# Low parts of the second block's key and value weight halves: subtraction moved from GpSimd to VectorE

## The diff under test

On GpSimd `lo_upto` now stops at half 15 (`e_end` is 16), and its two calls for halves 16 to 23 are gone. On VectorE `hi_upto` makes, for a half of 16 or more, the low part straight behind its cast. The subtraction's operands and output are the same, and so are all places from which `hi_upto` is called.

```diff
@@ GpSimd
         def lo_upto(n):
 
-            while lo_n[0] < min(n, N_HALVES):
+            while lo_n[0] < min(n, e_end):
...
         lo_upto(E[-1]["end"])
         rsqrt(1, 0)
         rsqrt(1, 1)
-        lo_upto(E[-1]["end"] + 1)
         rsqrt(1, 2)
-        lo_upto(N_HALVES)
@@ VectorE
         def lo_upto(n):
 
+            if n > e_end:
+                lo_n[0] = max(lo_n[0], e_end)
             while lo_n[0] < n:
                 h = lo_n[0]
                 w = ncols_of[h]
...
                 hi_n[0] += 1
+                if h >= e_end:
+                    lo_upto(h + 1)
```

## What the kernel has to compute

```python
h = rmsnorm(x, norm_mix_g[l])
proj = h @ w_in[l]
(ml_q, ml_k, ml_v, ml_o, ml_i, ml_f,
 sc_b, sc_c, sc_u,
 sb_q, sb_k, sb_v,
 g_ml, g_sc, g_sb) = jnp.split(proj, offsets, axis=-1)
...
y_sb = stick_breaking(sb_q..., sb_k..., sb_v...)
...
x = x + merged @ w_out[l]
h2 = rmsnorm(x, norm_mlp_g[l])
x = x + jnp.square(jax.nn.relu(h2 @ w_up[l])) @ w_down[l]
```

## The kernel as it stood

| what | us |
|---|---|
| median of 3 runs (lowest, highest) | 745.92 (745.25, 746.79) |
| the profiled execution, device time | 748.42 |
| its slowest core's span (core 5); core 2; core 6, the shortest | 746.6; 746.1; 741.4 |
| TensorE, VectorE, ScalarE, GpSimd busy in that span | 690.4, 335.8, 230.0, 175.9 |

### Profiler output for the unedited kernel

The page is one execution under the profiler, slowest core; times in us unless marked ns, Lnnn a source line. Parts: engine busy times, 40 slices in busy tenths (PEclk is TensorE's granted clock), DMA queues, the critical chain, the costliest instruction groups (busy, mean ns, idle before and its releaser), DMA issues.

```text
span 746.6 us, 9513 instructions; the slowest of 8 cores (741.4 to 746.6 us)
## 1 busy us (share of the span) xinstructions
PE 690.4 (92%) x3884; PEld 429.0 (57%) x3884; DVE 335.8 (45%) x655; ACT 230.0 (31%) x410; POOL 175.9 (24%) x87
## 2 busy tenths in 40 slices
PE   1879999999998999999997999999999999899964
PEld 0457667777885667667555555555577567433311
DVE  6675996253787677763235141113220037610000
ACT  3524324333308787740123122111010146401000
POOL 2502631120129991025303122222020000000000
PEclk9999999999999999999999999999999999999999
DMA  8998333111340531049446759588893999999994
GB/s 256 322 289 285 128 115 112 57 56 59 112 112 21 165 114 44 1 159 312 150 170 181 230 170 293 174 283 275 245 326 125 305 298 330 340 321 309 342 322 150
DMA packets 52765, 150.38 MB, mean 201 GB/s; under 512 B 3945, under 2 KB 5481, under 8 KB 52722
## 3 DMA queue, kind: packets, MB, share of 16 engines
q1 hardware_dynamic: 44480, 134.63, 56.1%
q10 hardware_dynamic: 8242, 15.15, 6.6%
HBM read 145.03 MB, written 4.46 MB: 200 GB/s over the span
## 4 chain that ended last, share of the span: by engine, by line
PE 76%; issue 11%; DVE 6%; DMA 3%; ACT 3%; ACTq 1%; SPq 0%; POOLq 0%; POOL 0%; DVEq 0%
PE psum L775 33%; PE psum L1116 10%; PE psum L1016 4%; DMA raw<-in_ada_w 2%; PE psum L843 2%; PE psum L1008 2%; PE psum L1319 2%; PE psum L1059 2%; PE psum L992 2%; PE psum L982 2%; PE psum L1299 2%; PE psum L1346 1%; PE psum L1128 1%; PE psum L1184 1%; PE psum L1336 1%
## 5 line engine op out<-in xcount | busy, mean ns | idle before, releaser
L681 POOL TENSOR_TENSOR rstd<-stat,neg_half 128x1 f32<-128x1 f32 (+5 forms) x17 | 29.3, 1722 | 366.5 <-DVE stat L2060 223.8
L775 PE MATMUL psum<-w_hi,h_hi 128*128 128x512 f32 (+1 forms) x256 | 104.6, 408 | 1.8 <-DVE h_lo L2034 1.8
L775 PE MATMUL psum<-w_hi,h_lo 128*128 128x512 f32 (+1 forms) x256 | 100.0, 391 | 0.0
L775 PE MATMUL psum<-w_lo,h_hi 128*128 128x512 f32 (+1 forms) x256 | 99.9, 390 | 0.0
L670 POOL TENSOR_TENSOR w_lo<-raw,w_hi 128x2048 fp32r<-128x2048 f32 x11 | 51.0, 4643 | 122.6 <-DVE w_hi L1934 122.6
L775 PEld LDWEIGHTS psum<-w_hi,h_hi 128*128 128x128 f32 x256 | 48.1, 188 | 23.7 <-issue 10.9
L775 PEld LDWEIGHTS psum<-w_lo,h_hi 128*128 128x128 f32 x256 | 48.1, 188 | 10.4
L775 PEld LDWEIGHTS psum<-w_hi,h_lo 128*128 128x128 f32 x256 | 48.1, 188 | 10.2 <-issue 1.0
L2005 DVE TENSOR_SCALAR steps<-keys,thr 128x512 bf16<-128x512 f32 x112 | 52.5, 544 | 2.4 <-PE psum L843 2.4
L1116 PE MATMUL psum<-raw,h_own 128*64 128x512 f32 x208 | 49.2, 602 | 0.0
L696 POOL TENSOR_SCALAR steps<-keys,thr 128x512 bf16<-128x512 f32 x16 | 35.4, 2217 | 53.7 <-PE psum L843 46.6
(11 more groups left out here) (469 smaller groups left out, 1268.0 us busy)
## 6 DMA issues: line engine op xcount, KB each, us to landing
raw<-in_w_in SPq DMA_DIRECT2D x43, 1024.0 KB, 9.6
raw<-in_ada_w SPq DMA_DIRECT2D x12, 1024.0 KB, 16.7
raw<-in_w_out SPq DMA_DIRECT2D x7, 1024.0 KB, 7.3
slot_pe<-in_w_in SPq DMA_DIRECT2D x7, 1024.0 KB, 10.8
bias_scratch<-bias_out ACTq DMA_DIRECT2D x16, 256.0 KB, 4.5
raw<-in_w_sc_proj SPq DMA_DIRECT2D x4, 1024.0 KB, 10.5
bias<-bias_scratch ACTq DMA_DIRECT2D x12, 256.0 KB, 3.8
slot_h_end<-in_w_in SPq DMA_DIRECT2D x3, 1024.0 KB, 10.9
```

Source lines behind the costliest of these rows:

```text
L681: pool.tensor_tensor(rstd[:, a:a + n], stat[:, a:a + n], neg_half[:, 0:n], ALU.pow).then_inc(s("rstd_ready"), 1)
L775: last = pe.matmul(out, lhs, rhs, start=(i == 0 and k == 0 and a == 0), stop=(i == c["halves"] - 1 and k == HK - 1 and a == 2))
```

## Forecast, written ahead of the run

TensorE, busy for 92% of the span, was taken as the bound, with gains only where the chain leaves it. Add 1.4 plus issue block 0.5 gives 1.9 us, so 745.9 becomes 744.0 us; range 742.8 to 746.1.

## On the chip

The edit hardly moved the run time (-0.32%).

The changed kernel takes 743.56 us (median of 5 runs, 742.48 to 743.75), the kernel before 745.92 us (5 runs beside it, 744.59 to 746.99). The ratio is 0.9968, 95% interval 0.9953 to 0.9982: between 1.3 and 3.5 us faster. The forecast was 744.0 us.

A forecast was written before the change was run, and what follows sets the result against it.

The forecast's parts named there:

- The add: Third row tile's residual add on VectorE: falls from 2.73 to 0.69 us, less 0.62 us product delay; gain 1.4 us.
- The issue block: ScalarE's four DMA issues, read as waiting for SyncE's three loads to drain: 0.5 us gain, between zero and 0.87.
- Shorter on the cores where it is long: Sign of being right: ScalarE's block of four issues gets shorter on the cores where it is long.
- The other halves: VectorE's subtractions for halves 17 to 23: cost and gain nothing, at worst 0.3 us at half 17.
- some 3 us: Half 17: VectorE's subtraction ends some 3 us before the cast of `wif`, which waits for the constants.
- The way to the end: From 404 us the time is TensorE's; tail loads start with a half's end there, so the whole tail moves along.
- The sum: Whole path: 1.4 + 0.5 = 1.9 us gained, median 744.0 us; chance 0.40.
- The add alone: Rival: only the add gets faster, ScalarE's issue block keeps its 3.98 us; 744.5 us, chance 0.28.
- The block wholly short: Rival: ScalarE's whole issue block gets as short as on core 6 (3.15 us); about 743.5 us, chance 0.13.
- The gain eaten: Rival: ScalarE's block or the constants end at the same time as now; 745.9 us, chance 0.10.
- Slower: Rival: the add's 2.73 us are not GpSimd's doing, and VectorE's subtraction delays it; 746.5 us and more, chance 0.09.

The follow-up runs named there:

- the rest alone: Against the kernel before: VectorE subtracts the low parts of halves 17 to 23, GpSimd keeps half 16; 746.10 us against 746.49, ratio 0.9996.
- the repeat: The changed kernel run once more, unaltered, on the same chip as the other runs; 744.69 us against 746.82 for the kernel before, ratio 0.9966.
- half 16 alone: Against the kernel before: VectorE subtracts only the low part of half 16, GpSimd keeps halves 17 to 23; 745.05 us against 746.49, ratio 0.9975.
- Half 16 early: Changed kernel with half 16's cast and subtraction moved up behind the residual add of row tile 0; 742.25 us against 746.49 for the kernel before, 0.9943.
- the two half experiments: Against the kernel before, VectorE subtracts either half 16 only (745.05 us, 0.9975) or halves 17 to 23 only (746.10 us, 0.9996).
- the later GpSimd: Kernel before with GpSimd's subtraction for half 16 put behind its power for row tile 2; 747.99 us against 746.82, ratio 1.0013.
- loads late: SyncE's three loads wait until ScalarE's four issues are over: in the kernel before 743.75 us (0.9961), in the changed kernel 742.10 us (0.9929).
- subtraction later: Changed kernel with half 16's subtraction placed behind the diagonal of row tile 2; 742.47 us against 746.49 for the kernel before, 0.9939.
- issues early: Changed kernel with three of ScalarE's four issues put ahead of its square of row tile 2; 742.28 us against 746.82 for the kernel before, 0.9935.

## Afterwards

### Why the prediction was right, and where it was not

**The add.** The step held. It takes 0.69 us, and the subtraction 2.29 us. The term was 1.4 us and measured 1.51. The 0.1 us is an overlap that the working left out: the product's record starts at 391.65 us, before the subtraction's ends at 391.73.

One reading on the way was wrong. The prediction says of both cases that the product ahead of the stretched instruction reads one input from PSUM. Ahead of `conv_b` stands this one, in the kernel before, core 5:

```profile
517.95 0.68 DVE L2418 TENSOR_TENSOR conv_a<-sc_z,cols 128x512 f32<-128x512 f32 x1
```

It reads the same two tiles as `conv_b`, neither of them in PSUM, and isn't stretched; it started 0.16 us ahead of GpSimd's subtraction (518.11). That subtraction takes 4.97 us, where GpSimd's subtractions for halves 16 to 21 and 23 take 4.54 to 4.60: here GpSimd seems to be the one that waits. With the 0.06 us by which GpSimd was ahead of the diagonal above, both cases say that the one that starts later stands still.

**The issue block.** That the block's length comes from SyncE's loads held. That ScalarE waits for the three to drain did not: the block ends about when the first of them lands, 1.9 us and more ahead of the second. The size is not settled either. The term was 0.5 us. The mean of eight cores is 3.79 and 3.84 us in the two profiles with the subtraction of half 16 on GpSimd (before, and the rest alone), and 3.42, 3.55 and 3.66 in the three with it on VectorE (changed, its repeat, half 16 alone). That is 0.27 us less on average, and since single cores spread by some 0.6 us about these means, I estimate an uncertainty of 0.2 us: half of the forecast, and barely more than nothing. The slowest core of the profile got exactly 0.5 (3.98 to 3.48), but two others show how little one core says. ScalarE's last issue in the changed kernel, of core 0 and then of core 3:

```profile
395.50 1.59 ACTq L1749 DMA_DIRECT2D vrow<-in_k_rows  x1
...
394.61 0.61 ACTq L1749 DMA_DIRECT2D vrow<-in_k_rows  x1
```

Core 0's whole block is 4.18 us, over its 3.86 before; core 3's is 2.64, under its 3.40. "Shorter on the cores where it is long", one of the prediction's signs, came out for cores 2, 5 and 7 and not for core 0. Counted from the cast, SyncE's three loads left 2.29 us sooner (3.57 us after it instead of 5.86) and ScalarE's block 1.51 sooner. So the distance between them grew by 0.78 us, against 0.87 worked out. The prediction let the block's end follow the loads by up to 1 us for each. Half 16 early shows less: a distance of 5.62 us instead of 0.81 makes the block 1.6 us shorter, a third of a microsecond for each, which would give 0.26 us for 0.78 (an estimate, from the means of these two kernels). The changed kernel takes only a corner of this term: moved wholly apart, loads and block would give 1.88.

**The other halves.** "Nothing" for seven halves was right in sum: moved alone, they gave 0.9996. One by one, core 5, VectorE behind halves 17, 18, 21 and 22:

```profile
407.37 0.27 DVE L2335 CAST wif_hi<-wif 128x32 fp32r<-128x32 f32 x2 [1.12 <-DMA vrow<-in_k_rows]
...
431.92 0.69 DVE L2344 TENSOR_TENSOR qt_lo<-psum,qt_hi 128x512 fp32r<-128x512 f32 x1 [1.07 <-ACT qt_hi L1770]
...
494.68 0.69 DVE L2401 TENSOR_TENSOR sc_zT<-psum,sc_c 128x512 f32<-128x512 f32 x1
...
516.18 0.69 DVE L2421 TENSOR_TENSOR conv_b<-sc_z,cols 128x512 f32<-128x512 f32 x1
```

The casts of `wif` still wait for the constants, now for 1.12 us (the "some 3 us" of the prediction doesn't follow from its rows: 3.69 less 2.29 is 1.4), and take 0.27 us instead of 1.02; TensorE wants the result at 409.85. Behind half 18 VectorE still has 1.07 us of idle time. `sc_zT` now starts behind the subtraction with no idle time before it, as foreseen, and TensorE is 50.00 of 50 us busy there. `conv_b` is back at 0.69 us.

**The way to the end.** It held: 171.2 us and 72.6 us on core 5 in both kernels, and the tail's DMA share is 1.00 in both. The tail itself, from that load to the end, takes 95.1 to 98.9 us over the cores of these two profiles, which is more spread than the whole effect. So that it moves as a block rests on the medians, not on the profile.

**The sum.** The path became 1.87 us shorter in this pair of profiles (means; the two parts, rounded, are 1.51 and 0.37), against the 1.9 predicted, and 1.74 in the repeat. That the sum fits so closely is partly luck: the add gave a little more than its term and the block, as far as can be told, less. The measured 2.36 us, and 2.1 in the repeat, are 0.4 to 0.5 us more than the path shows, within the interval.

**The rivals.** The add alone (744.5): the nearest, and not excluded. Its 1.4 us lie inside the interval of the result (1.3 to 3.5 us), and the block got shorter by 0.27 us with an uncertainty of 0.2. Its reason falls in any case, since the block's length does depend on the loads. The block wholly short (743.5): its time lies nearest to the median, but not its mechanism; the block keeps 3.4 us and more. The gain eaten (745.9): excluded by the interval, that of the repeat too. Slower (746.5 and more): its premise, that the add isn't stretched by GpSimd, falls with the two half experiments and the later GpSimd. What I had not among the rivals was the kind that the later GpSimd showed, a standstill that moves to the next instruction.

### What to carry to other kernels

Look for an instruction whose twin a few microseconds before is several times shorter, and ask what GpSimd is doing: moving the overlap's cause helps only if it is moved clear of every urgent VectorE instruction, the next small one included. A move of work to a faster engine is worth what the one instruction on the path gets back, here one of eight, and where the moved work is put is worth as much again (1.4 us here). Small DMA issues in the instruction stream of an engine on the path should not follow another engine's large loads by a microsecond or two (with the last load 0.8 to 1.6 us ahead the block took 3.4 to 3.8 us on the mean of the cores, with 5.6 us it took 2.21); they can be issued ahead of the wait, or the loads behind them: this was worth as much as the change itself.

### What was not expected of the hardware

**Issues that grow behind another engine's loads.** ScalarE's four issues take 1.90 us with SyncE's three loads behind them. With the three just ahead, whose own issues are over, they take up to 5.18 us (core 2 of the kernel before, 2.43 of them in the last issue). Yet the first of the four, `wif`, takes 0.38 to 0.41 us in every profile of this case; only those that follow closely on another of ScalarE's own grow. `vrow` by itself takes 0.28 us with loads on their way. Nor do the three loads have to be there: with the issues early, ahead of them, `fold` takes 1.37 to 1.75 us on three cores and 0.45 on the other five. That the block ends about when the first load lands is the nearest that these profiles come to a cause; what an issue waits for stays open.

**TensorE's clock behind the gap.** In some executions of some cores the granted clock is down towards half behind the gap ahead of the first key tile, in one or two of the rows below, which are 4 us each. Here is core 7 of the repeat of the changed kernel, by windows, and its first products:

```profile
396.00:400.00 4.00, 2.14 (x17) 1.86 (x16) 0.27 (x1) 0.40 (x1) 0.00 (x0) 1.00 1.00 273
400.00:404.00 4.00, 2.92 (x7) 2.37 (x8) 3.78 (x8) 3.49 (x8) 0.00 (x0) 0.54 0.92 297
404.00:408.00 4.00, 4.00 (x12) 2.00 (x13) 3.96 (x4) 0.00 (x0) 0.00 (x0) 0.60 0.76 244
```

```profile
401.08 0.77 PE L773 MATMUL psum<-h_hi,w_hi 128*128 128x512 f32 x1 [2.70 <-DVE h_lo L1955]
401.64 0.63 PE L773 MATMUL psum<-h_lo,w_hi 128*128 128x512 f32 x1
```

The products take 0.63 us instead of 0.39 (the lower of the two levels, 1.2 GHz), behind 2.70 us of idle time, and this core needs 173.37 us from its first key tile to the load behind half 22, where the cores whose clock holds need 171.13 to 171.19; 1.0 us had been expected for a fall, not 2.2. The usual case is milder: core 2 takes 172.17 us both before (idle 3.46 us, clock 0.66 then 0.91) and after (idle 2.08 us, clock 0.59), 1.0 us more than the cores beside it. The idle time alone doesn't settle it: core 7 of the profile of before idled 2.58 us and kept its clock. At this gap the clock fell on cores that had idled between 1.85 and 3.46 us, and on no core of the kernels in which the gap is under 0.9 us (loads late, subtraction later, issues early, half 16 early). With half 16 alone it fell on five of eight cores, with the rest alone on five, in the profiles of before and of the changed kernel on one each. As the slowest core sets the time, a kernel without the gap is also rid of this microsecond, and that may be why its medians move by more than the shift; that it is the whole of the difference was not shown.
